# Prompt attention over pairs of heads, with the values as the stationary operand and the probabilities divided on GpSimd

### What is the reference?

```python
CHUNK, Q_BLOCK, N_HEADS, QK_NOPE, QK_ROPE, V_HEAD, SEQ = 64, 128, 8, 64, 32, 64, 1024

def mla_scores(qn, qr, kn, kr):
    s = jnp.einsum('bqhd,bkhd->bhqk', qn, kn) + jnp.einsum('bqhr,bkr->bhqk', qr, kr)
    return s.astype(jnp.float32) * MLA_SCALE

def mla_attend_prompt(qn, qr, kn, kr, v):
    B, S = qn.shape[:2]
    key_chunk = jnp.arange(S) // CHUNK
    def block(i):
        s0 = i * Q_BLOCK
        qn_b = lax.dynamic_slice_in_dim(qn, s0, Q_BLOCK, axis=1)
        qr_b = lax.dynamic_slice_in_dim(qr, s0, Q_BLOCK, axis=1)
        sc = mla_scores(qn_b, qr_b, kn, kr)
        q_chunk = (s0 + jnp.arange(Q_BLOCK)) // CHUNK
        sc = jnp.where(key_chunk[None, :] <= q_chunk[:, None], sc, -jnp.inf)
        p = jax.nn.softmax(sc, axis=-1).astype(v.dtype)
        return jnp.einsum('bhqk,bkhd->bqhd', p, v)
    out = lax.map(block, jnp.arange(S // Q_BLOCK))
    return out.transpose(1, 0, 2, 3, 4).reshape(B, S, N_HEADS * V_HEAD)

# in token_mixer
out = jnp.concatenate([attn, y_conv], axis=-1) @ lp['w_out']
```

### What was edited?

The 64 steps now go over pairs of heads: the two heads of a pair take turns on the same query tile, so that two steps end in one weighing. The values (128 keys x 64 columns of a head) become the stationary operand and the turned probabilities (128x128) the moving one; the first head of the pair writes PSUM partitions 0 to 63, the second 64 to 127, chunk by chunk in alternation. The number of matmuls stays the same. The result comes out turned (features on partitions, queries along the row); ScalarE copies it to a new tile `attnT`, and `turn_mix` no longer turns the attention's rows, while ScalarE and VectorE split `attnT` and the convolution's half of the row in two instructions each instead of one. Since a turned result can't be divided by a factor for each partition, the probabilities are divided before they are turned: VectorE takes the reciprocal of the row sum, GpSimd multiplies the probabilities by it in SBUF, and the transposes wait for that. The turned probabilities get a third buffer; the split keys and queries get four sets instead of two, whose shared rows are copied by nine DMAs at the start. Eight parts (keys or queries of half a head) are prepared before the first step instead of four, in all banks of PSUM; the others come one to a step in eight of the sixteen steps of a pair, through a single bank. Two of the four copies of the values out of PSUM move from ScalarE to VectorE, and the load of `w_out` moves from before the steps to after the scores of the 48th.

```diff
-        pr, prT = pair(WORK + 4096, D), pair(WORK + 6144, PT, P)
-        kT_hi, kT_lo, qT_hi, qT_lo = ([rounded[:, at + u * D:at + (u + 1) * D] for u in (0, 1)] for at in (0, 2 * D, 4 * D, 6 * D))
+        pr, prT = pair(WORK + 4096, D), pair(WORK + 6144, PT, P) + [area(LOWS + D, PT, P)]
+        kT_hi, kT_lo, qT_hi, qT_lo = ([rounded[:, (4 * u + q) * D:(4 * u + q + 1) * D] for u in range(4)] for q in range(4))
...
+
+        def own_set(h):
+            return 2 * ((h // 2 + 1) % 2) + h % 2
+
+        def part_of(j):
+
+            pair_of_heads, r = divmod(j, 8)
+            return 2 * pair_of_heads + r // 2 % 2, r // 4
+
+        PREP_BANKS = [x[:, c:c + 512] for x in (*T, *M) for c in (0, 512)]
+
+        def prep_bank(j):
+            return PREP_BANKS[min(j, 7)]
+
+        def prep_in_step(g):
+
+            k = g % (2 * PT)
+            return 8 * (g // (2 * PT)) + 8 + k - 2 if 2 <= k < 10 and g < 6 * PT else None
+
+        def head_and_tile(g):
+            return 2 * (g // (2 * PT)) + g % 2, ORDER[g // 2 % PT]
...
+            sp.wait_ge(pads_ready, 2)
+            sp.wait_ge(att_high, 4)
+            sp.wait_ge(kT_ready, 4)
+            for h in (1, 2, 3):
+                for parts, r0, r1 in ((kT_hi, DN, SEEN), (kT_lo, DN, HW), (qT_hi, HW, SEEN)):
+                    sp.dma_start(parts[own_set(h)][r0:r1, :].bitcast(f32), parts[own_set(0)][r0:r1, :].bitcast(f32)).then_inc(sets_in, 16)
...
-            for k in range(KT):
-                sp.dma_start(w_out_raw[k], w_out_rows[:, k, :]).then_inc(win_lo_in, 16)
...
+            sp.wait_ge(s_ps, 3 * 2 * PT)
+            for k in range(KT):
+                sp.dma_start(w_out_raw[k], w_out_rows[:, k, :]).then_inc(win_lo_in, 16)
...
-            def keys(h, c):
-                out, head, rows = T[1][0:DN, 512:], slice(h * DN, (h + 1) * DN), slice(c * 512, (c + 1) * 512)
+            def keys(j):
+                h, c = part_of(j)
+                if j > 7:
+                    pe.wait_ge(qT_ready, j // 2)
+                out, head, rows = prep_bank(j)[0:DN, :], slice(h * DN, (h + 1) * DN), slice(c * 512, (c + 1) * 512)
                 nc.tensor.matmul(out, wk_hi[:, head], latT_hi[:, rows], start=True, stop=False)
                 nc.tensor.matmul(out, wk_hi[:, head], latT_lo[:, rows], start=False, stop=False)
                 nc.tensor.matmul(out, wk_lo[:, head], latT_hi[:, rows], start=False, stop=True).then_inc(kT_ps, 1)
 
...
             def scores(g):
-                h, n = divmod(g, PT)
-                u, i = h % 2, ORDER[n]
+                h, i = head_and_tile(g)
...
                 for c in range(0, (i + 1) * P, 512):
                     c1 = min(c + 512, (i + 1) * P)
-                    nc.tensor.matmul(T[n % 2][:, c:c1], qT_hi[u][0:SEEN, q], kT_hi[u][0:SEEN, c:c1], start=True, stop=False)
-                    nc.tensor.matmul(T[n % 2][:, c:c1], qT_hi[u][0:HW, q], kT_lo[u][0:HW, c:c1], start=False, stop=False)
-                    got = nc.tensor.matmul(T[n % 2][:, c:c1], qT_lo[u][0:HW, q], kT_hi[u][0:HW, c:c1], start=False, stop=True)
+                    nc.tensor.matmul(T[g % 2][:, c:c1], qT_hi[u][0:SEEN, q], kT_hi[u][0:SEEN, c:c1], start=True, stop=False)
+                    nc.tensor.matmul(T[g % 2][:, c:c1], qT_hi[u][0:HW, q], kT_lo[u][0:HW, c:c1], start=False, stop=False)
+                    got = nc.tensor.matmul(T[g % 2][:, c:c1], qT_lo[u][0:HW, q], kT_hi[u][0:HW, c:c1], start=False, stop=True)
                 got.then_inc(s_ps, 1)
 
-            def weigh_values(g):
-                h, n = divmod(g, PT)
-                i = ORDER[n]
-                pe.wait_ge(pT_ready, g + 2)
-                pe.wait_ge(o_done, g + 1)
-                o = M[1][:, (n % 2) * 512:(n % 2) * 512 + DV]
+            def turn_probs(g):
+                pe.wait_ge(rrms_ready, NT + g + 1)
+                pe.wait_ge(pT_ready, g + 1)
+                transposes(M[0], pr[g % 2], head_and_tile(g)[1] + 1).then_inc(pT_ps, 1)
+
+            def weigh_values(m):
+                h, i = head_and_tile(2 * m)
+                pe.wait_ge(pT_ready, 2 * m + 3)
+                pe.wait_ge(o_done, m + 2)
                 for c in range(i + 1):
-                    got = nc.tensor.matmul(o, prT[n % 2][:, c, :], value[:, c, h * DV:(h + 1) * DV], start=(c == 0), stop=(c == i))
+                    for s in (0, 1):
+                        got = nc.tensor.matmul(M[1][s * DV:(s + 1) * DV, m % 2 * P:(m % 2 + 1) * P], value[:, c, (h + s) * DV:(h + s + 1) * DV],
+                                               prT[(2 * m + s) % 3][:, c, :], start=(c == 0), stop=(c == i))
                 got.then_inc(o_ps, 1)
...
+            keys(0)
+            turn_queries(1)
             pe.wait_ge(value_ready, 2)
-            keys(0, 0)
-            pe.wait_ge(value_ready, 3)
-            turn_queries(0, 1)
-            pe.wait_ge(kT_ready, 4 + 1)
-            keys(0, 1)
-            pe.wait_ge(value_ready, 4)
+            keys(2)
+            turn_queries(3)
+            pe.wait_ge(q_turned, NT + 1)
+            keys(4)
+            turn_queries(5)
+            pe.wait_ge(q_turned, NT + 2)
+            keys(6)
+            turn_queries(7)
             pe.wait_ge(att_high, 4)
             pe.wait_ge(kT_ready, 4)
-            pe.wait_ge(pads_ready, 3)
+            pe.wait_ge(pads_ready, 2)
             scores(0)
             scores(1)
             for g in range(PT * H):
-                h, n = divmod(g, PT)
-                pe.wait_ge(exp_done, g + 3)
-                pe.wait_ge(pT_ready, g + 1)
-                transposes(M[0], pr[n % 2], ORDER[n] + 1).then_inc(pT_ps, 1)
-                if n == 6 and h + 1 < H:
-                    pe.wait_ge(kT_ready, 4 + 2 * (h + 1) + 1)
-                    keys(h + 1, 1)
                 if g + 2 < PT * H:
                     scores(g + 2)
-                if n == 4 and h + 1 < H:
-                    pe.wait_ge(head_in[(h + 1) % 2], 16 * ((h + 1) // 2) + 16)
-                    keys(h + 1, 0)
-                if n == 5 and h + 1 < H:
-                    turn_queries(h + 1, 0)
-                    turn_queries(h + 1, 1)
-                if g > 0:
-                    weigh_values(g - 1)
-            weigh_values(PT * H - 1)
+                j = prep_in_step(g)
+                if j is not None:
+                    (turn_queries if j % 2 else keys)(j)
+                if g % 2 == 0 and g > 0:
+                    weigh_values(g // 2 - 1)
+                turn_probs(g)
+            weigh_values(PT * H // 2 - 1)
...
-                if t < PT:
-                    transposes(T[u], attn[:, t, :], 4)
                 transposes(T[u][:, 512:], conv_rows[t % 4], 4).then_inc(rowsT_ps, 1)
...
-            for c, src in enumerate((T[0], T[1], M[0], M[1])):
+            for c, src in enumerate((T[0], T[1])):
                 act.wait_ge(value_ps, c + 1)
                 nc.scalar.copy(value[:, 2 * c:2 * c + 2, :].rearrange("p i c -> p (i c)"), src[:, :]).then_inc(value_ready, 1)
 
-            def queries_scaled(h):
-                for half, src in enumerate((T[0], M[0])):
-                    act.wait_ge(qT_ps, 2 * h + half + 1)
-                    nc.scalar.mul(qT_hi[h % 2][0:HW, half * 512:half * 512 + 512], src[0:HW, 512:], MLA_SCALE).then_inc(att_high, 1)
-
-            def keys_high(h, c):
-                act.wait_ge(kT_ps, 2 * h + c + 1)
-                nc.scalar.copy(kT_hi[h % 2][0:DN, c * 512:(c + 1) * 512], T[1][0:DN, 512:]).then_inc(att_high, 1)
-
-            act.wait_ge(qT_ps, 1)
-            keys_high(0, 0)
-            queries_scaled(0)
-            keys_high(0, 1)
+            def part_high(j):
+                (h, half), cols = part_of(j), slice(part_of(j)[1] * 512, part_of(j)[1] * 512 + 512)
+                if j % 2:
+                    act.wait_ge(qT_ps, j // 2 + 1)
+                    nc.scalar.mul(qT_hi[own_set(h)][0:HW, cols], prep_bank(j)[0:HW, :], MLA_SCALE).then_inc(att_high, 1)
+                else:
+                    act.wait_ge(kT_ps, j // 2 + 1)
+                    nc.scalar.copy(kT_hi[own_set(h)][0:DN, cols], prep_bank(j)[0:DN, :]).then_inc(att_high, 1)
+
+            def exponentials(g):
+                w = (head_and_tile(g)[1] + 1) * P
+                act.wait_ge(negmax_ready, g + 1)
+                if g > 1:
+                    act.wait_ge(pT_ps, g - 1)
+                nc.scalar.activation(pr[g % 2][:, 0:w], T[g % 2][:, 0:w], ACT.Exp, bias=negmax[g % 2][:, 0:1],
+                                     scale=1.0, accum_out=rsum[g % 2][:, 0:1]).then_inc(exp_done, 1)
+
+            def keep_context(m):
+                h, i = head_and_tile(2 * m)
+                act.wait_ge(o_ps, m + 1)
+                nc.scalar.copy(attnT[:, h // 2, i * P:(i + 1) * P], M[1][:, m % 2 * P:(m % 2 + 1) * P]).then_inc(o_done, 1)
+
+            for j in range(6):
+                part_high(j)
+            exponentials(0)
+            part_high(6)
+            part_high(7)
             for g in range(PT * H):
```

(200 more changed lines are left out.)

4 lines of the change are left out of this document (removed).

### Where does the old version spend its time?

One profiled execution on the slowest core, in us unless ns is written; L12 is line 12 of the kernel. 1 busy time (PEld: TensorE's weight loads), 2 busy tenths in 40 slices (PEclk: granted clock), 3 DMA queues, 4 the chain that ended last, 5 costly groups with the idle time before them and its releaser, 6 DMA issues.

```text
span 1645.9 us, 21330 instructions
## 1 busy us (share of the span) xinstructions
PE 1568.5 (95%) x8466; PEld 1315.0 (80%) x8466; DVE 1017.5 (62%) x1335; ACT 783.7 (48%) x1105; POOL 259.3 (16%) x219
## 2 busy tenths in 40 slices
PE   7999999899998999999999988999999999999956
PEld 6877887788876888999878767888888888888842
DVE  5611111677755556222544548989989999999936
ACT  5411021544445012222422223878888888888834
POOL 0000000300035561000122211111011111111005
PEclk9999999999999999999999987999999999999987
DMA  9721111700022645100345545999999999999876
GB/s 353 255 75 39 41 56 59 251 20 21 2 89 62 229 156 200 59 26 14 128 150 177 160 166 190 374 377 389 389 396 393 394 401 396 394 399 383 327 272 285
DMA packets 85989, 351.70 MB, mean 214 GB/s; under 512 B 23411, under 2 KB 28147, under 8 KB 64133
## 3 DMA queue, kind: packets, MB, share of 16 engines
q1 hardware_dynamic: 75764, 330.43, 53.2%
q0 software_dynamic: 9216, 18.89, 3.0%
q10 hardware_dynamic: 912, 1.05, 0.3%
HBM read 321.93 MB, written 43.15 MB: 222 GB/s over the span
## 4 chain that ended last, share of the span: by engine, by line
PE 90%; DVE 3%; ACT 3%; DMA 2%; issue 1%; POOL 0%; DVEq 0%; SPq 0%; POOLq 0%; ACTq 0%
PE M L1299 26%; PE M L1016 11%; PE T L819 6%; PE M L792 6%; PE T L1299 5%; PE M L896 4%; PE T L731 4%; PE T L1360 2%; PE M L731 2%; PE T L1090 2%; PE T L1088 2%; PE T L1089 2%; PE M L1122 2%; PE M L1104 2%; PE T L1418 2%; PE M L1229 1%
## 5 line engine op out<-in xcount | busy, mean ns | idle before, releaser
L1841 DVE TENSOR_TENSOR rounded<-beside,rounded 128x1024 fp32r<-128x1024 f32 (+1 forms) x397 | 472.6, 1234 | 53.5 <-ACT rounded L1728 43.5
L1299 PE MATMUL M<-rounded 128*128 128x512 f32 x1908 | 461.2, 392 | 2.7 <-ACT rounded L1763 1.9
L1299 PEld LDWEIGHTS M<-rounded 128*128 128x128 f32 x1908 | 355.8, 188 | 77.4 <-ACT rounded L1763 2.1
L1728 ACT CAST rounded<-beside 128x1024 fp32r<-128x1024 f32 x256 | 260.5, 1049 | 69.7 <-DMA beside<-in_w_exp_up 58.5
L1016 PE MATMUL M<-rounded 128*128 128x512 f32 x816 | 196.6, 395 | 2.9 <-ACT rounded L1598 1.6
L1016 PEld LDWEIGHTS M<-rounded 128*128 128x128 f32 x816 | 150.1, 188 | 33.7 <-issue 2.0
L1738 ACT CAST rounded<-beside 128x1024 fp32r<-128x1024 f32 x128 | 127.8, 1050 | 26.8 <-DMA beside<-in_w_exp_down 18.4
L1841 DVE TENSOR_TENSOR rounded<-T,rounded 128x512 fp32r<-128x512 f32 (+2 forms) x98 | 92.6, 948 | 34.2 <-ACT rounded L1611 17.6
L1299 PE MATMUL T<-rounded 128*128 128x512 f32 x384 | 108.7, 398 | 0.0
L2500 POOL DMA_INDIRECT expert_rows<-beside,route_out x32 | 36.6, 1144 | 380.5 <-ACT beside L1769 365.2
L731 PE MATMUL T<-tables,arena 128*128 128x128 f32 x548 | 77.1, 285 | 15.1 <-DMA arena<-in_mem_prompt 6.9
(11 more groups left out here) (362 smaller groups left out, 2430.0 us busy)
## 6 DMA issues: line engine op xcount, KB each, us to landing
beside<-in_w_exp_gate SPq DMA_DIRECT2D x64, 1024.0 KB, 8.0
beside<-in_w_exp_up SPq DMA_DIRECT2D x64, 1024.0 KB, 10.9
beside<-in_w_exp_down SPq DMA_DIRECT2D x32, 2048.0 KB, 11.4
arena<-x_rows SPq DMA_DIRECT2D x27, 512.0 KB, 3.7
x_rows<-arena SPq DMA_DIRECT2D x18, 512.0 KB, 3.1
arena<-expert_rows SPq DMA_DIRECT2D x9, 1024.0 KB, 12.7
arena<-in_x_prompt SPq DMA_DIRECT2D x16, 512.0 KB, 4.0
arena<-in_cache_mem_k SPq DMA_DIRECT2D x8, 1024.0 KB, 5.5
```

The costliest lines, as they stand in the source:

```text
L1299: got = nc.tensor.matmul(out, x[xs], (high, low)[ws](w)[:, c:c + 512], start=(first and n == 0), stop=(last and n == 2))
L1728: nc.scalar.copy(as_both(high(c)), both_raw(c)).then_inc(gu_high, 1)
L1841: return nc.vector.tensor_tensor(out, x, highs.bitcast(f32), ALU.subtract)
```

### How fast was the old version?

| | |
|---|---|
| median of 3 runs | 1651.27 us (1648.36 to 1653.23) |
| span of the profiled execution | 1645.9 us |
| TensorE busy in it | 1568.5 us (95%) |
| VectorE busy | 1017.5 us (62%) |
| ScalarE busy | 783.7 us (48%) |
| GpSimd busy | 259.3 us (16%) |
| chain that ended last | TensorE 90%, VectorE 3%, ScalarE 3%, DMA 2% |
| TensorE, weighing the values (L896) | 576 matmuls, 4% of the chain |
| prompt attention in the span | from about 303 to 472 us |

### Faster or slower?

The edit cost 0.73% of the run time.

The changed kernel takes 1658.97 us (median of 4 runs, 1656.57 to 1665.22) beside 1649.82 us for the kernel before in the same comparison: the ratio is 1.0073, with a 95% interval of 1.0055 to 1.0091, so about 12 us slower by the ratio (the two medians alone differ by 9 us). The forecast was 1624 us, with a range of 1608 to 1655 us. The execution that was profiled is the slowest of the four, with 1665.22 us.

What follows compares the result with a forecast made beforehand. TensorE sets the pace before; after, VectorE's chain was to hold narrow tiles and TensorE wide ones. Steps -28, start +4, w_out product -3 give -27 us: 1624 us, range 1608 to 1655 us.

Steps and rivals of the forecast that it cites:

- the start: Before the first step: waiting for four more prepared parts and nine DMAs was to lose about 4 us.
- 141 us for the 64 steps: Attention's 64 steps: narrow tiles held by VectorE's chain, wide ones by TensorE, near 141 us instead of 169 us.
- TensorE's work (121 us): TensorE's need for the attention stretch, some 121 us, if the weighing falls from about 71 to about 36 us.
- the chain of maximum, exponential, read-out and reciprocal (116 us): These four follow one another in every step: about 1.81 us at the mean of 576 keys, 116 us for 64 steps.
- the two halves of the array work at once: Weighing on TensorE: neighbouring matmuls in different column halves overlap, so it falls from about 71 to about 36 us.
- The rival of the prediction: Halves take turns, weighing stays 71 us, GpSimd and start add bubbles: about 1659 us; slower by over 0.3% got 0.16.
- GpSimd's multiplication: Multiplying probabilities by the reciprocal in each step: about 0.6 us a step, hidden behind the next scores.
- the product with w_out: After attention: 32 transposes of 0.117 us leave this product, about 3 us won.

### Why the forecast of a faster kernel was wrong

**The main cause.** The kernel became 0.73% slower because TensorE's instructions wait in a ring for VectorE's queue. Inside the steps the keys and queries of later heads are prepared part by part through a single PSUM bank, which is free only when VectorE has made the low half of the part before (the part less its rounded copy). This subtraction stood behind the copy of the turned probabilities, and TensorE's next part, its weighing and its transposes stood behind the subtraction. With only these two instructions of VectorE in the other order the kernel went from 1.0073 to 0.9979 of the time before, 15.5 us, and the steps of a pair of heads from 44.8 to 39.8 us. The second cause is the start: with the second step waiting for three of the nine DMA copies of the shared rows instead of all, the kernel went from 1.0073 to 1.0035, 6 us. Both edits together gave 17 us, not 21.

**The step that failed: 141 us for the 64 steps.** They took 183.5 us in the profiled execution. The prediction had two sums for them, TensorE's work (121 us) and the chain of maximum, exponential, read-out and reciprocal (116 us), and put the steps about a sixth above the larger. Nothing contradicts the terms of these sums: TensorE's work for a pair is about 32 us, an estimate from the 42.5 us before, which were nearly dense, less the 10 us that the weighing saved, and the maximum and the exponential measured about what they did before (810 and 795 ns at 640 keys). But the measured pair was 44.8 us, longer than either sum for a quarter of the steps. What was missing is the path through VectorE's queue: the copy and the low half, which stand in no term, and the wait for the one bank behind them. The profile before gave the durations of the operations that it shared, the diff gave the order of the queues, and the walk through one step of both was left out.

**Right: the two halves of the array work at once.** Forecast 36 us for the weighing in place of 71; measured 0.054 us an instruction, 31 us, with matmuls that start in twos within 8 ns. The prediction held this for its least sure step, as no row of before showed two such matmuls side by side. The trace before did show them, in a product of the sample tokens' attention (0.053 us for a weight load), so this doubt could have been settled there. The rival of the prediction named almost the measured time (1659 us), but by halves that take turns and a longer way through GpSimd. The halves don't take turns and GpSimd's part cost nothing; of what it named only the start was there, so its time was met by luck.

**Mis-sized: GpSimd's multiplication.** Forecast 0.6 us a step from a cast of 1024 columns in 1.03 us; measured 1.72 us in the mean, 2.85 us for 1024 columns. It cost nothing here, as the prediction said for a shorter one: with one column multiplied (0.28 us) the pair stayed at 44.8 us and the kernel at 1.0069. Moved to VectorE, where the median tile took 0.52 us, the division made the pair 47.1 us.

**Mis-sized: the start.** Forecast 4 us lost. The second step waited 5.4 us for the DMA copies, and TensorE's clock was 0.50 in the ten microseconds behind it; with the wait cut to three copies the kernel gained 6 us.

**Right in direction: the product with w_out.** Forecast 3 us gained by leaving out 32 transposes; from the first matmul of this product to the end the kernel took 1108.3 instead of 1112.9 us. Of these 4.6 us, 2.5 lie between the first and the last matmul at this line of the program (425.1 instead of 427.6 us); the rest lies behind them, and no run says where it comes from.

**What stays open.** With both causes taken away the kernel takes 0.9970 of the time before, 5 us less, and not the 27 us forecast; the 64 steps take 164.5 us in the profiled execution, not 141, and a pair needs 39.8 us where TensorE's work is about 32. No single run accounts for these 8 us. They are not in the prepared parts alone: the last pair, which prepares nothing and so has less work, took 36.0 us in the changed kernel, 36.0 with the low part first and 36.1 with one column on GpSimd. With the low part first, TensorE's matmuls wait 13.0 us for the copy of the turned probabilities in the 64 steps (8.4 us at the weighing, 4.6 at the transposes), about 3 us a pair; with the weighing moved behind the transposes as well, and three copies at the start, that wait falls to 5.4 us, one of the weight loads for GpSimd comes (20.0 us, against 1.0), and the pair gets longer, 41.1 us; with GpSimd shortened too it is 40.4 us and the wait for the copy is back (10.6 us). This suggests several rings of nearly one length, which no run shows by itself. Part of the idle time may be the array's change of shape: behind each of the 32 weighings the next weight load begins 0.17 us late with nothing in the profile that it waits for, an estimate of at most 1.4 us for the eight of a pair. The Trainium skill, TensorEngine Tiling (Array Packing), section "Key Properties", says that a change of the tiling mode drains TensorE; the trace shows such a gap behind each weighing, and no run here took them away.

### What carries over to other kernels?

When a change takes work from the engine that was full, write down one step of every engine's queue in program order and walk the rings through it, since the new limit is often an instruction that waits behind another's wait and not the longest operation. A buffer of one bank between two engines belongs in that walk, and its release should stand ahead of any instruction of the releasing engine that waits for something late. Idle time of the engine named as releaser, here 2.78 us of VectorE ahead of its copy, suggests that an order and not a rate is to be changed; exchanging two instructions tests it.

### What did the runs show of the hardware?

GpSimd's multiplication of float32 by a factor for each partition in SBUF took 283 ns for one column, 924 ns for 256 and 2845 ns for 1024, about 2.5 ns a column, while its cast took 1.03 us for 1024 columns; VectorE's same multiplication took 286 ns at the least (128 columns) and 754 ns at the most (1024). Float32 weighing with weights of 128x64 and 128 moving columns, in two halves of the array by turns, went at 0.054 us for a load and matmul, two starting within 8 ns. Between the last weight load of this form and the next one of another shape stood 0.17 us, behind all 32 weighings of the changed kernel. In the changed kernel one idle stretch of TensorE of 5.4 us was followed by ten microseconds at 1.2 GHz.
